# Layer 0's attention: the pieces of the modulation begin one unit later in their heads

### What is the reference?

```
def ada_modulation(cond, w_ada, b_ada):
    m = jax.nn.silu(cond) @ w_ada + b_ada            # 1024 -> 6 * 1024, two conditions, for each of two layers
    return jnp.split(m[:, None, :], N_ADA, axis=-1)
...
for i in range(DEPTH):
    sh1, sc1, g1, sh2, sc2, g2 = ada_modulation(c, ada_w[i], ada_b[i])
    h = modulate(x, norm_mix[i], sh1, sc1)
    ...                                              # layer 0: 8 heads; keys k, queries q, values v from latents
    s = jnp.einsum('bqhd,bkhd->bhqk', q, k) * scale
    p = jax.nn.softmax(s, axis=-1)
    o = jnp.einsum('bhqk,bkhd->bqhd', p, v)
    ...
    x = x + g1 * mix
    x = x + g2 * mlp(modulate(x, norm_mlp[i], sh2, sc2))
```

### What does the change do?

In heads 1 to 5 every modulation piece begins one unit later: at units 4, 16, 28 and 40 in odd heads instead of 3, 15, 27 and 39, and at 13, 25, 37 and 49 in even heads instead of 12, 24, 36 and 48. Nothing else is changed; the order of tasks is the same, no operation is added or taken away.

```
--- before
+++ after
@@ def tasks(g) @@
     if 1 <= h <= 5:
-        first = 3 if h % 2 else 12
+        first = 4 if h % 2 else 13
         k, part = divmod(u - first, 12)
         if u >= first and k < 4 and part < 4:
             out.append(("A", (h - 1) * 4 + k, part))
```

### What did one profiled run look like?

How to read it: one execution, slowest core, us unless ns; L and a number is a source line. 1 busy time by engine, 2 the same in 40 slices (tenths; PEclk the granted TensorE clock), 3 DMA queues, 4 the chain that set the end, 5 groups by cost and what they waited for, 6 DMA issues and landing times.

```text
span 2263.1 us, 32064 instructions; the slowest of 8 cores (2252.8 to 2263.1 us)
## 1 busy us (share of the span) xinstructions
PE 1955.0 (86%) x9628; PEld 870.6 (38%) x9628; DVE 1300.3 (57%) x1859; ACT 1074.3 (47%) x1434; POOL 396.9 (18%) x358
## 2 busy tenths in 40 slices
PE   1788866899999997889999997588999888999998
PEld 0233432243434333334444443344444323444443
DVE  0334355555545544556666668557777755565656
ACT  3244335688888894341111113468878853212120
POOL 2302203242433301430000002201100005100000
PEclk9988687999999998999999999789999969999999
DMA  9541103175657442032222224414314160433233
GB/s 183 110 70 24 26 15 79 44 131 100 126 96 121 85 145 35 3 56 38 38 38 38 38 38 121 76 33 62 66 43 75 29 158 0 56 56 58 38 56 112
DMA packets 108322, 153.61 MB, mean 68 GB/s; under 512 B 14208, under 2 KB 70464, under 8 KB 106624
## 3 DMA queue, kind: packets, MB, share of 16 engines
q0 software_dynamic: 72224, 82.38, 25.5%
q1 hardware_dynamic: 35936, 69.19, 10.5%
HBM read 216.58 MB, written 17.33 MB: 103 GB/s over the span
## 4 chain that ended last, share of the span: by engine, by line
PE 74%; DVE 8%; issue 7%; ACT 6%; DMA 3%; POOL 1%; another core or an unknown queue 1%; DVEq 0%; ACTq 0%; POOLq 0%
PE psum L677 73%; DMA x_b<-xall 2%; DVE x L1302 2%; DVE tmp_m L1302 1%; ACT E L1751 1%; ACT h_mlp L1752 1%; ACT sstat L1751 1%; DMA w<-w_mlp 1%; DVE rot L1302 1%; DVE KT L1302 1%; DVE PL L1305 1%; DVE KTL L1302 1%; ACT sq_m L1751 1%; DVE w L1507 1%
## 5 line engine op out<-in xcount | busy, mean ns | idle before, releaser
L677 PE MATMUL psum<-h_mlp,w 128*128 128x512 bf16 (+1 forms) x2240 | 503.5, 380 | 16.2 <-ACT relu L1751 12.4
L1751 ACT ACTIVATE PT<-psum 128x1024 bf16<-128x1024 f32 (+1 forms) x440 | 422.2, 988 | 87.6 <-PE psum L677 81.2
L677 PE MATMUL psum<-act,w 128*128 128x512 bf16 (+1 forms) x1792 | 387.5, 378 | 12.9 <-DVE xT L1302 12.9
L1751 ACT ACTIVATE relu<-psum 128x512 f32<-128x512 f32 (+1 forms) x224 | 131.9, 590 | 529.2 <-PE psum L677 518.5
L677 PEld LDWEIGHTS psum<-h_mlp,w 128*128 128x128 bf16 x2240 | 219.5, 99 | 273.2 <-issue 32.3
L1305 DVE TENSOR_TENSOR act<-relu 128x512 bf16<-128x512 f32 (+1 forms) x224 | 152.9, 684 | 232.1 <-ACT relu L1751 232.1
L677 PE MATMUL psum<-QT,KT 96*128 96x512 bf16 (+2 forms) x896 | 256.6, 369 | 25.8 <-issue 14.8
L677 PEld LDWEIGHTS psum<-act,w 128*128 128x128 bf16 x1792 | 176.2, 98 | 221.6 <-issue 19.8
L677 PE MATMUL psum<-PT,Vh 128*128 128x512 bf16 (+2 forms) x896 | 256.9, 369 | 0.6 <-ACT PT L1751 0.6
L1302 DVE SCALAR_TENSOR_TENSOR xT<-psum,mods,xT 128x512 f32<-128x512 f32 (+1 forms) x288 | 208.7, 733 | 49.4 <-PE psum L677 27.1
L1302 DVE SCALAR_TENSOR_TENSOR x<-psum,mods,x 128x512 f32<-128x512 f32 x216 | 160.1, 750 | 37.6 <-PE psum L677 18.2
(11 more groups left out here) (181 smaller groups left out, 2187.5 us busy)
## 6 DMA issues: line engine op xcount, KB each, us to landing
w<-w_mlp POOLq DMA_DIRECT2D x32, 1024.0 KB, 14.0
w<-w_ada POOLq DMA_DIRECT2D x24, 1024.0 KB, 11.1
x_b<-xall POOLq DMA_DIRECT2D x9, 1024.0 KB, 16.0
T<-rbt SPq DMA_DIRECT2D x16, 512.0 KB, 4.2
RA<-scr_k SPq DMA_DIRECT2D x40, 192.0 KB, 4.2
xT<-xall SPq DMA_DIRECT2D x3, 2048.0 KB, 15.2
x<-scr_x SPq DMA_DIRECT2D x3, 2048.0 KB, 29.9
RB<-scr_k SPq DMA_DIRECT2D x40, 128.0 KB, 4.5
```

What stands on the lines that cost most here:

```text
L677: return eng.matmul(out, lhsT=lhsT, rhs=rhs, start=start, stop=stop)
L1751: return eng.activation(out=out, in_=in_, func=func, scale=scale)
```

### How fast was the old version?

| | before |
|---|---|
| median of 3 executions | 2263.67 us (2263.64 to 2389.71) |
| the profiled execution | 2264.69 us |
| its span on the slowest core | 2263.1 us (cores 2252.8 to 2263.1) |
| PE busy | 1955.0 us, 86% |
| DVE busy | 1300.3 us, 57% |
| ACT busy | 1074.3 us, 47% |
| chain that ended last | PE 74%, DVE 8%, issue 7%, ACT 6%, DMA 3% |
| ACT exponentials of layer 0's attention | x440, 422.2 us, 988 ns each; 81.2 us idle before them until PE |
| granted TensorE clock, the 8 cores | 0.926 to 0.935 of full |

### What did the forecast say?

Layer 0's attention was taken as a single chain with ScalarE and TensorE nearly level. Gains of 11.7 + 6.0 = 17.7 us, less about 1 us for remaining waits, gave 2247 us, 0.7% less, between 2242 and 2256 us.

### Faster or slower?

Change in run time: -0.62%.

| | before | after |
|---|---|---|
| median of 4 executions | 2263.65 us | 2250.19 us |
| ratio, 95% interval | | 0.9938, 0.9921 to 0.9954 |
| the profiled execution | 2264.69 us | 2249.84 us |
| its span, slowest core | 2263.1 us (core 0) | 2248.2 us (core 3) |
| mean of the spans of the 8 cores | 2258.9 us | 2243.0 us |

The kernel is 13.5 us faster, 0.6%, and the interval is clear of 1.

A forecast was written before the change was run, and what follows sets the result against it.

The forecast's parts named there:

- The cause of the gain: Layer 0's attention: TensorE stood still 15 times, 15.4 us, until VectorE had read a block; one unit's work covers this.
- A theory by which only the spacing of the tasks matters: Experiments' rival: gain comes from task spacing among units and against VectorE's normalization, whatever they wait for; no chance given.
- That the gain lies on the path: Layer 0's attention is a single chain of units and later stages begin when it ends, so all 17.7 us count.
- The size of one wait: Behind key blocks in layer 0's attention: 1.3 us gained for each of nine pieces, 11.7 us.
- the six query pieces: Modulation pieces behind query blocks in layer 0's attention: 1.0 us gained for each of six, 6.0 us.
- The wait that was to remain: Before modulation matmuls: at most 0.1 or 0.2 us of the wait stays; about 1 us taken off in all.
- The feared new wait: Odd heads: late addition delays the key matmul 1.4 us or more in nine places; about 2266 us; no separate chance.

### Why the prediction held in its mechanism and was 3 us too hopeful in its size

**The cause of the gain: shown.** The prediction said that TensorE stood still fifteen times in layer 0's attention, until VectorE had read a key or a query block out of the PSUM bank that the modulation piece is about to write, and that one more unit of scores and values in between would cover this. The measured 13.5 us (2263.65 to 2250.19 us) comes from that. Before, those waits sum to 15.4 us (9.0 in nine places behind key blocks, 6.4 in six behind query blocks); after, they are zero, and the stretch of the attention that holds all modulation pieces is 14.7 us shorter on the median core (292.7 to 278.0 us). With the pieces left in their old units and only VectorE's key read cut from 0.76 to 0.29 us, the waits fell by 4.2 us and the stretch by 4.2 us. Begun one unit earlier than in the kernel before, the pieces waited 14.1 us more, the same stretch took 27.6 us more (the other half went with a lower clock, below) and the kernel took 2295.28 us. A theory by which only the spacing of the tasks matters allows neither.

The bank has to be waited for although a modulation piece needs 8 of its 512 columns. The Trainium skill, page "PSUM — Partial Sum Buffer", section "PSUM bank collisions raise a hardware error", asks that PSUM be guarded by bank and quadrant and not by address, since a write into a bank that another engine is reading is not arbitrated. The kernel does so; no run here tried the overlap.

**That the gain lies on the path: held.** The stage is one chain of units, and the stages behind it took the same time: from the end of the attention to the end of the span 1389.1 us before and 1388.5 us after, on the mean of the eight cores.

**The size of one wait: the step that failed.** The prediction took 1.3 us for each of nine pieces behind a key block, from ScalarE's gap of 1.59 us less its usual 0.2 to 0.3, although TensorE's own wait was 1.01 us. With the odd heads' nine pieces moved alone the stretch fell by 9.2 us, 1.02 us each: TensorE's wait was the right term. ScalarE's gap overstates it, because part of the gap comes back: over the stretch ScalarE's idle time fell by 9.8 us with these nine moved, not by 11.7. In the full change it came back in small pieces. In one place of head 3 ScalarE's six exponentials beside the modulation matmuls take 6.09 us from first to last where they took 5.97, as TensorE's units with modulation parts are 1.01 to 1.07 us long there and ScalarE's exponentials about 0.99; and over the stretch TensorE's waits for ScalarE and its issue gaps grew by 3.7 us. For the six query pieces it took 1.0 us each; moved alone they gave 0.75 us each, moved together with the nine 0.92 us. So 17.7 us less 1 for waits that stay should have been 9.2 + 5.5 = 14.7 us. The wait that was to remain, 0.1 or 0.2 us a piece, did not: there is no idle time before the pieces. The terms account for 2.0 us of the 3.2 us by which the time was missed (16.7 forecast, 14.7 in the stretch).

**The last 1 to 2 us: not settled.** The metric is the slowest core. In the profiled executions the cores start the attention up to 15 us apart before and 11 us after, and the mean span fell by 15.9 us, the median time by 13.5. A late start is not the whole of it: after the change the slowest core is the one that started last (367.0 us), but before it started at 363.8 us, when another had started at 369.8, and lost its time behind the attention (1392.8 us against 1389.1 on the mean). What makes one core the slowest was not tested.

**The feared new wait: not there.** The prediction's way to a slower kernel was that the piece's addition, now one unit before the next key block and queued behind VectorE's normalization, would come too late. In head 3 the addition ended at 605.81 us and the key matmul started at 605.95 us, 0.14 us later, where the prediction's figures leave about 0.2. Over the whole stretch TensorE waited for no read of VectorE.

**What it left out: the clock.** The prediction's sum has no term for TensorE's clock, and for the median core that was right: in the kernel before the granted clock stayed at 1.00 through this stretch on six of the eight cores, and the change could win nothing there. On the other two it fell once to the 1.2 GHz level, behind the one wait of 1.45 us that every core had, and they won 1.2 and 1.4 us more than the rest. One unit the other way a sum without the clock would have failed. With the pieces begun one unit earlier than before the stalls were 1.7 to 2.3 us long, the clock fell nine times on every core, each time for some 3 us, and stood at 0.95 over the whole stretch; the loss was 27.6 us where the waits account for 14.1. The Trainium skill, page "TensorE: Matmul & The Clock Gate", section "What's actually happening", says that the clock is gated by how busy the array has been lately and knows two rates. The trace agrees on the two rates: 0.59 us for a pair of score matmuls before the fall and 1.01 us after it, and a granted clock of 1.00 and 0.50. On the first part it agrees as far as this goes: on the core followed through all its stalls, each of the nine falls stood 0.7 to 2.0 us behind the end of a stall of 1.69 to 1.94 us, but six stalls of that length or more, the longest of 2.26 us among them, had no fall behind them.

### What carries over to other kernels?

When several small tasks share one PSUM bank, list for each what the engine in front does between the last task's matmul and this one, and put one more unit of independent work there if the read is longer; here two units behind two reads and three behind three were just enough (the modulation matmul began 0.26 and 0.27 us after the read ended, and where TensorE stood waiting it had begun 0.25 us after it), and two units behind a single read had never waited. Price such a change by the wait of the engine that stalls, not by the gap of the engine it feeds: a pipeline near balance takes part of that gap back. Look at both ends of the move, since the last part comes nearer to the next task by as much as the first part moves away from the one before.

### What did the runs show of the hardware that was not expected?

The step in the clock. Moving the same work from stalls of about 1.0 us to stalls of 1.7 to 2.3 us, some 15 us apart in an otherwise busy TensorE, took the granted clock of the stretch from 1.00 to 0.95 and nearly doubled the loss (27.6 us for 14.1 us of waits). The clock did not fall behind every stall: it fell nine times for fifteen of them, and stalls of one length, 1.94 us, had a fall behind them in six places and none in three. Nor was a stall as long as that needed. A wait of 1.45 us had a fall behind it on two of the eight cores of the kernel before and on none of the sixteen that had the same wait in the kernels with only the odd heads moved and with the shorter read. The fall came 0.7 to 2.0 us after the stall had ended, when the engine was busy again, and lasted some 3 us, so in a timeline the slow matmuls do not stand beside their cause.

A read of 64 columns on 64 partitions cost VectorE 0.29 us where 512 columns cost 0.76: an eighth of the columns for 38% of the time.
